# Channel and square sums in the free columns of finished PSUM banks, a reciprocal row in PSUM, and per-bank waits after the recurrence's sigmoids

### What is the reference?

```python
def layer_norm(x, g, b):
    mu = jnp.mean(x, axis=-1, keepdims=True)
    var = jnp.mean(jnp.square(x - mu), axis=-1, keepdims=True)
    return (x - mu) * lax.rsqrt(var + LN_EPS) * g + b

def token_mixer(u, ...):
    z = u @ w_in                                  # 1024 x 6144
    u_rnn, u_gelu, c_val, c_gate, z_ga, z_gb = jnp.split(z, SPLITS, axis=-1)
    h = rg_lru(causal_depthwise_conv(u_rnn, ...), ...)   # two sigmoids per channel block
    y_a = (h * jax.nn.gelu(u_gelu)) @ w_rnn_out
    c = causal_depthwise_conv(c_val * jax.nn.sigmoid(c_gate), ...)
    c = jax.nn.silu(layer_norm(c, conf_ln_g, conf_ln_b))
    y_b = c @ w_conf_out
    mixed = jax.nn.sigmoid(z_ga) * y_a + jax.nn.sigmoid(z_gb) * y_b
    return mixed @ w_out
```

### What was edited?

The channel sums move from ahead of chunk 45 (bank 2) to right behind chunk 44 into the columns 256 to 511 of its own bank 0, and the sums of squares from ahead of chunk 50 (bank 5) to right behind chunk 50 into the same columns of its bank 2. Both are announced by the chunk's own semaphore, and their readers wait for that. The waits for bank 2 and for its reader are dropped. The reciprocal of the layer norm's root is written to PSUM bank 6 and read from there by the two multiplications. The first z_ga chunks wait for the sigmoid that read their own bank, not for the fifteenth of sixteen.

```diff
--- before.py
+++ after.py
@@ -147,6 +147,7 @@
 GFIN_SLOT = 8
 HALVED = 2
 LRU_BANKS = 6
+MEAN_AFTER, SQUARES_AFTER = 2 * (K_GB + 2), 2 * (K_YA + 1)
 WLO_PARTS = 2
 
 
@@ -322,7 +323,6 @@
         dve_conv = sem("dve_conv")
         dve_tap = sem("dve_tap")
         dve_rtap = sem("dve_rtap")
-        pe_sum = sem("pe_sum")
         dve_cent = sem("dve_cent")
         dve_chunks = sem("dve_chunks")
         gp_chunks = sem("gp_chunks")
@@ -577,7 +577,7 @@
                 if k in (K_YB - 1, K_YB):
                     load_unit(2 * LOW + k - K_YB + 1)
                 if k == K_YB + 1:
-                    sp.wait_ge(pe_sum, 2)
+                    sp.wait_ge(pe_chunk, KC + SQUARES_AFTER + 1)
                     load_unit(2 * LOW + 2)
                 if k == K_WOUT - 1:
                     load_unit(2 * LOW + 3)
@@ -872,8 +872,8 @@
             take_gb(0)
             weight_hi(K_YA)
             take_gb(1)
-            act.wait_ge(pe_sum, 1)
-            act.activation(lnw[:, 0, :], ps[:, 2, 0:T], ACT.Copy, scale=1.0 / D).then_inc(act_mean, 1)
+            act.wait_ge(pe_chunk, KC + MEAN_AFTER + 1)
+            act.activation(lnw[:, 0, :], ps[:, MEAN_AFTER % 4, T:2 * T], ACT.Copy, scale=1.0 / D).then_inc(act_mean, 1)
             weight_hi(K_YA + 1)
             take_gb(2)
             for h, half in enumerate(C_HALVES):
@@ -884,8 +884,8 @@
                 act.activation(bufB[:, half, :], cpad[:, half, CONVW - 1:], ACT.Square).then_inc(act_sq, 1)
             weight_hi(K_YA + 2)
             take_gb(3)
-            act.wait_ge(pe_sum, 2)
-            act.activation(lnw[:, 2, :], ps[:, 5, 0:T], ACT.Sqrt, scale=1.0 / D, bias=stat[:, 20:21]).then_inc(act_sq, 1)
+            act.wait_ge(pe_chunk, KC + SQUARES_AFTER + 1)
+            act.activation(lnw[:, 2, :], ps[:, SQUARES_AFTER % 4, T:2 * T], ACT.Sqrt, scale=1.0 / D, bias=stat[:, 20:21]).then_inc(act_sq, 1)
             weight_hi(K_YA + 3)
             take_ya(0)
             weight_hi(K_YB)
@@ -1186,9 +1186,9 @@
             v.wait_ge(dve_squares, 2)
             v.tensor_tensor(bufB[:, 0:2, :], bufB[:, 0:2, :], bufB[:, 4:6, :], ALU.add).then_inc(dve_chunks, 1)
             v.wait_ge(act_sq, 3)
-            link(v.reciprocal(lnw[:, 0, :], lnw[:, 2, :]))
+            link(v.reciprocal(ps[:, 6, 0:T], lnw[:, 2, :]))
             for half in C_HALVES:
-                v.tensor_tensor(centred[:, half, :], centred[:, half, :], bcast(lnw[:, 0:1, :], 1, KC // 2), ALU.mult
+                v.tensor_tensor(centred[:, half, :], centred[:, half, :], bcast(ps[:, 6:7, 0:T], 1, KC // 2), ALU.mult
                                 ).then_inc(dve_norm, 1)
             for h, half in enumerate(C_HALVES):
                 operand_lo(4 + h, bufC_r[:, half, :], bufC[:, half, :], cpad_r[:, half, 0:T])
@@ -1537,7 +1537,7 @@
                 elif c % (KC // WLO_PARTS) == 0:
                     pe.wait_ge(gp_wlo, WLO_PARTS * POOL_LO.index(k) + c // (KC // WLO_PARTS) + 1)
 
-            def split_panel(k, x_hi, x_lo, before, operand=None):
+            def split_panel(k, x_hi, x_lo, before, operand=None, after=None):
 
                 w_hi, w_lo = slot_kn(ring_r, HI_SLOT + k % SEG), slot_kn(ring_r, MIX_SLOT + k % SEG)
 
@@ -1549,12 +1549,28 @@
                 for m in (2 * k, 2 * k + 1):
                     before(m)
                     cols = slice((m % 2) * P, (m % 2 + 1) * P)
-                    split_products(ps[:, m % 4, 0:T], lambda c: w_hi[:, c, cols], lambda c: w_lo[:, c, cols],
-                                   lambda c: x_hi[:, c, 0:T], lambda c: x_lo[:, c, 0:T],
-                                   before=(lambda c: first_use(k, c)) if m == 2 * k else None).then_inc(pe_chunk, 1)
+                    last = split_products(ps[:, m % 4, 0:T], lambda c: w_hi[:, c, cols], lambda c: w_lo[:, c, cols],
+                                          lambda c: x_hi[:, c, 0:T], lambda c: x_lo[:, c, 0:T],
+                                          before=(lambda c: first_use(k, c)) if m == 2 * k else None)
+                    if m == after:
+                        last = channel_sums(m)
+                    last.then_inc(pe_chunk, 1)
 
             def evac_bank(m):
                 pe.wait_ge(act_evac, KC + max(m - 3, 0))
+
+            def channel_sums(m):
+                if m == MEAN_AFTER:
+                    pe.wait_ge(gp_chunks, 2)
+                    pe.wait_ge(dve_conv, KC)
+                    parts = [lnw[:, 1, :], lnw[:, 2, :], cpad[:, 6, CONVW - 1:], cpad[:, 7, CONVW - 1:]]
+                else:
+                    pe.wait_ge(dve_chunks, 1)
+                    parts = [bufB[:, 0, :], bufB[:, 1, :]]
+                for i, part in enumerate(parts):
+                    last = pe.matmul(ps[:, m % 4, T:2 * T], ones[:, :], part, start=(i == 0), stop=(i == len(parts) - 1),
+                                     skip_group_check=True)
+                return last
 
             first_panel()
             parameter_columns()
@@ -1575,35 +1591,16 @@
                 pe.matmul(lru_bank(m), lruw[:, w, c, :], bufB[:, c, :], start=True, stop=True
                           ).then_inc(pe_lru, 1)
 
-            def channel_sums(bank, parts):
-                for i, part in enumerate(parts):
-                    last = pe.matmul(ps[:, bank, 0:T], ones[:, :], part, start=(i == 0), stop=(i == len(parts) - 1))
-                last.then_inc(pe_sum, 1)
-
             def ga_bank(m):
                 if m < 2 * K_GA + 4:
-                    pe.wait_ge(act_lru, max(2 * KC - 1, 2 * KC - 3 + m - 2 * K_GA))
+                    pe.wait_ge(act_lru, 2 * KC - 3 + m - 2 * K_GA)
                 else:
                     evac_bank(m)
-                if m == 2 * (K_GB + 2) + 1:
-                    evac_bank(m + 1)
-                    pe.wait_ge(gp_chunks, 2)
-                    pe.wait_ge(dve_conv, KC)
-                    channel_sums(2, [lnw[:, 1, :], lnw[:, 2, :], cpad[:, 6, CONVW - 1:], cpad[:, 7, CONVW - 1:]])
-                if m == 2 * (K_GB + 3):
-                    pe.wait_ge(act_mean, 1)
 
             for k in range(K_GA, K_YA):
-                split_panel(k, u_hi, u_lo, ga_bank)
-
-            def square_sums(m):
-                if m == 2 * (K_YA + 1):
-                    pe.wait_ge(dve_chunks, 1)
-                    channel_sums(5, [bufB[:, 0, :], bufB[:, 1, :]])
-                evac_bank(m)
-
+                split_panel(k, u_hi, u_lo, ga_bank, after=MEAN_AFTER)
             for k in range(K_YA, K_YB):
-                split_panel(k, bufA_r, bufG_r, square_sums, operand=4 + 1)
+                split_panel(k, bufA_r, bufG_r, evac_bank, operand=4 + 1, after=SQUARES_AFTER)
 
             def yb_bank(m):
                 m -= 2 * K_YB
```

### Where does the old version spend its time?

The page is one execution under the profiler, slowest core; times in us unless marked ns, Lnnn a source line. Parts: engine busy times, 40 slices in busy tenths (PEclk is TensorE's granted clock), DMA queues, the critical chain, the costliest instruction groups (busy, mean ns, idle before and its releaser), DMA issues.

```text
span 440.1 us, 9389 instructions
## 1 busy us (share of the span) xinstructions
PE 416.6 (95%) x3722; PEld 341.2 (78%) x3722; DVE 236.5 (54%) x527; ACT 202.0 (46%) x344; POOL 156.4 (36%) x97
## 2 busy tenths in 40 slices
PE   8999999999999999999999899969789999999992
PEld 8899999998999999999987556634555575565751
DVE  2989999999999977985365121111102111211115
ACT  7774556849987499466152313210302033032123
POOL 4299998885999959007100000000000000000001
PEclk9999999999999999999999999998969999999998
DMA  8996888863676398979996999999999999999972
GB/s 294 295 288 221 293 292 290 294 239 97 149 233 201 113 373 287 333 243 363 407 375 234 420 418 421 418 414 417 421 421 418 422 414 421 422 419 420 413 288 97
DMA packets 58770, 143.03 MB, mean 325 GB/s; under 512 B 5044, under 2 KB 43964, under 8 KB 47976
## 3 DMA queue, kind: packets, MB, share of 16 engines
q1 hardware_dynamic: 58712, 142.44, 85.4%
q10 hardware_dynamic: 16, 0.00, 0.0%
HBM read 141.39 MB, written 1.05 MB: 324 GB/s over the span
## 4 chain that ended last, share of the span: by engine, by line
PE 51%; DVE 35%; DMA 4%; ACT 4%; SPq 2%; issue 2%; POOLq 0%; POOL 0%; ACTq 0%; DVEq 0%
DVE ps L1120 21%; PE ps L1767 14%; PE ps L1728 8%; PE ps L1827 6%; PE ps L1519 5%; PE ps L1520 5%; PE ps L1521 5%; DMA ring<-in_w_up 4%; PE ps L1700 3%; PE ps L1470 3%; DVE ps L1133 1%; ACT xslot L949 1%; SPq L537 1%; DVE cpad L1179 1%; DVE ps L1168 1%
## 5 line engine op out<-in xcount | busy, mean ns | idle before, releaser
L701 POOL TENSOR_TENSOR ring_r<-ring,ring_r 128x1024 fp32r<-128x1024 f32 x58 | 147.6, 2575 | 48.1 <-ACT ring_r L754 47.9
L1519 PE MATMUL ps<-u_hi,ring_r 128*128 128x256 f32 x368 | 102.2, 278 | 0.9 <-ACT bufC L842 0.5
L1520 PE MATMUL ps<-u_lo,ring_r 128*128 128x256 f32 x368 | 101.6, 276 | 0.0
L1521 PE MATMUL ps<-u_hi,ring_r 128*128 128x256 f32 x368 | 101.6, 276 | 0.0
L1120 DVE SCALAR_TENSOR_TENSOR ps<-cpad,par,ps 128x256 f32<-128x256 f32 x232 | 92.1, 482 | 1.1 <-ACT ps L787 1.1
L707 POOL TENSOR_TENSOR hres<-xslot,ring 128x512 f32<-128x512 f32 x1 | 1.3, 1269 | 223.7 <-ACT xslot L1008 223.7
L754 ACT ACTIVATE ring_r<-ring 128x2048 fp32r<-128x2048 f32 x34 | 65.3, 1920 | 11.3 <-DMA ring<-in_w_in 6.1
L1519 PEld LDWEIGHTS ps<-u_hi,ring_r 128*128 128x128 f32 x368 | 69.1, 188 | 1.7 <-ACT bufC L842 0.9
L1520 PEld LDWEIGHTS ps<-u_lo,ring_r 128*128 128x128 f32 x368 | 69.1, 188 | 0.0
L1521 PEld LDWEIGHTS ps<-u_hi,ring_r 128*128 128x128 f32 x368 | 69.1, 188 | 0.0
L1384 DVE SCALAR_TENSOR_TENSOR y_lo<-ps,wslot,y_hi 128x1024 fp32r<-128x1024 f32 x9 | 11.6, 1283 | 72.4 <-ACT y_hi L945 72.4
(11 more groups left out here) (285 smaller groups left out, 704.5 us busy)
## 6 DMA issues: line engine op xcount, KB each, us to landing
ring<-in_w_in SPq DMA_DIRECT2D x22, 1024.0 KB, 5.4
ring<-in_w_gate SPq DMA_DIRECT2D x16, 1024.0 KB, 12.3
ring_high<-in_w_gate SPq DMA_DIRECT2D x16, 1024.0 KB, 23.2
ring<-in_w_up SPq DMA_DIRECT2D x16, 1024.0 KB, 16.3
ring<-in_w_down SPq DMA_DIRECT2D x12, 1024.0 KB, 18.8
ring<-in_w_down SPq DMA_DIRECT2D x20, 512.0 KB, 13.1
extra<-in_w_up SPq DMA_DIRECT2D x8, 1024.0 KB, 25.7
ring<-in_w_rnn_out SPq DMA_DIRECT2D x4, 1024.0 KB, 5.0
```

Source lines behind the costliest of these rows:

```text
L701: gp.tensor_tensor(ring_r[:, MIX_SLOT + k % SEG, cols], ring[:, MIX_SLOT + k % SEG, cols], ring_r[:, HI_SLOT + k % SEG, cols].bitcast(F32) ...
L1519: pe.matmul(dst, w_hi(k), x_hi(k), start=(k == 0), stop=False)
L1520: pe.matmul(dst, w_hi(k), x_lo(k), start=False, stop=False)
L1521: last = pe.matmul(dst, w_lo(k), x_hi(k), start=False, stop=(k == KC - 1))
```

### How fast was the old version?

| | |
|---|---|
| median of three runs | 443.56 us (442.14 to 444.78) |
| the profiled execution's own time | 442.92 us |
| its span in the profile | 440.1 us |
| TensorE matmul busy | 416.6 us (95%) |
| VectorE busy | 236.5 us (54%) |
| ScalarE busy | 202.0 us (46%) |
| GpSimd busy | 156.4 us (36%) |
| HBM read | 141.39 MB, 324 GB/s over the span |

### What was expected?

TensorE was taken to set the pace, busy almost without a break from 107 to 205 us. 443.56 - 1.5 (three waits) + 0.1 (what y_b still waits) = about 442.2 us, range 440.8 to 443.6.

### Did it help?

The kernel needs nearly the same time, 0.46% more.

The changed kernel took 446.47 us (median of 21 runs), the kernel before 444.74 us in the same sessions: a ratio of 1.0046 with a 95% interval of 1.0023 to 1.0068, or about 2.0 us slower. The forecast was 442.2 us against 443.56, 0.3% faster. The profiled execution of the changed kernel took 444.68 us, with a span of 442.8 us. Each ratio here is formed from the fast runs of both kernels alone, so it need not be the quotient of the medians beside it.

The account below looks back on a forecast made before the run.

Parts of the forecast that it names:

- The gain on which the forecast rested: On TensorE's path from 107 to 205 us: three waits go, 1.5 us off, and most of it stays.
- Three waits go, that is 1.5 us off TensorE's path: TensorE's waits for the recurrence's sigmoids (0.5 us), a bank ahead of the channel sums (0.4), the added squares (0.6) vanish.
- The sums end near 160.5 us and the root hardly moves: Layer norm: moved sums slip from 159.6 to about 160.5 us, but the root waited for its table until 160.57 us.
- The norm's two products lose 2.6 us with the reciprocal in PSUM, and the last low part of y_b's operand takes 1.2 us: Ahead of y_b's second half: products 2.6 us shorter from 5.12; last low part 1.2 instead of 3.09 us, ending near 175.3.
- The forecast's last term: At y_b: 0.1 us that it still waits, added back to the forecast time.
- y_b waits the gain away: Slower case at y_b: GpSimd no sooner, last low part stays 3.09 us, root slips; about 0.6 us more, 444.2 us.
- The relaxed sigmoid wait: At the recurrence's end: each gate chunk asks only for the sigmoid that read its own bank, removing a 0.5 us wait.

### Why was the prediction wrong?

- **The main cause.** The gain on which the forecast rested was not there to be had, and the change moved the sums of squares from a time in which TensorE had to wait anyway onto its path. Chunk 50 of the projections (the third of y_a's eight) goes to PSUM bank 2, which ScalarE empties only after the squares, themselves behind VectorE's long chain, and a weight conversion. Before, the bank came free at 159.0 us; TensorE waited 0.6 us for the squares, summed them for 0.8 us, and started chunk 50 at 159.2 us, so that nearly all of this lay in the shadow of the bank. In the changed kernel it waits 1.3 us for the bank, starts chunk 50 at 159.5 us, which is 0.1 us earlier than before counted from the recurrence's first matmul, and then does the sums: 0.9 to 1.0 us more on the path. With the sums left behind chunk 50 but the bank emptied early the kernel's ratio to before was 0.9946 (0.9916 to 0.9975), against 1.0046 (1.0023 to 1.0068) of the changed kernel: the wait for the bank is what stood between the change and its gain. (In its trace the matmuls of the routing came 3.4 us earlier than in the changed kernel's first: 1.5 us by the earlier start of chunk 50, 1.6 us by a shorter spacing of the matmuls, of which below, and 0.3 us that stood at the recurrence already.) The sums' place was tested twice. With them and the wait for the recurrence's fifteenth sigmoid put back the ratio was 0.9965, and with that wait alone put back 1.0028; with the sums alone put back it was 0.9998. Both point the same way, by 0.5 to 0.6%, but in the first pair's traces about 1.6 of 2.4 us are that longer spacing and about 1.0 us the sums.
- **"Three waits go, that is 1.5 us off TensorE's path": the step that failed.** The waits did go, all three. They were added up as if TensorE set its own pace there. But four traces of kernels with the moved sums (three of the changed kernel, one with the sigmoid's wait back) waited 1.28, 1.30, 1.72 and 1.93 us for bank 2 and started chunk 50 between 159.31 and 159.50 us all the same: what TensorE gains earlier becomes a longer wait. A fifth, 2.9 us late already at the recurrence, waited 0.44 us. Of the 1.5 us, 0.1 us was left at chunk 50. The wait for the bank didn't show in the trace before, since the bank came free 0.2 us ahead of the end of TensorE's other work. With the bank emptied early chunk 50 did start 1.5 us earlier than in the changed kernel, counted from the recurrence.
- **"The sums end near 160.5 us and the root hardly moves": wrong, by the same oversight.** It took chunk 50 to start near 157 us (160.5 less 2.7 for the chunk and 0.8 for the sums). In the changed kernel chunk 50 started at 159.50 us, the sums at 162.35 us, and the root, the layer norm's square root, at 163.41 instead of 160.59 us.
- **"The norm's two products lose 2.6 us with the reciprocal in PSUM, and the last low part of y_b's operand takes 1.2 us": right in size.** 5.12 became 2.35 us (2.8 us less) and 3.09 became 1.22 us. The Trainium skill, page "SBUF — State Buffer", section "Who interferes with whom", says that a VectorE instruction with two SBUF inputs contends with a GpSimd instruction that reads SBUF. The trace agrees: beside a busy GpSimd the products took 1.77 and 3.43 us with both operands in SBUF and 1.22 us each with one in PSUM, and of the two equal low parts, both with two SBUF operands, the one beside GpSimd took 3.23 us and the one after it had finished 1.22 us. Where the root was on time, with the sums put back, the last low part ended at 175.46 us, next to the 175.3 forecast. In the changed kernel it ended at 177.93 us, and y_b's second half, due about 178.8 us, no longer waited for it. The forecast's last term, 0.1 us that y_b still waits, has no row behind it: a low part that ends at 175.3 us lies ahead of a TensorE that comes at 177.2 - 1.5 = 175.7 us.
- **The way to a slower kernel that was considered, "y_b waits the gain away": the wrong mechanism.** The loss arose ahead of y_b, and y_b waited for nothing that the trace shows.
- **A term that the sum lacked: the spacing of the matmuls.** Behind the squares' sums the fp32r matmuls of 256 columns started 117.9 ns apart in all three traces of the changed kernel and 113.3 ns in one of the two of the kernel before, 1.6 to 1.8 us over the stretch. Counted from the recurrence's first matmul to those of the routing, the changed kernel's first trace is 2.25 us longer than the first of before: 1.0 us for the sums and 1.6 us for the spacing, less 0.1 us at chunk 50 and 0.2 us that y_b no longer waits. Against the second of before, which had the longer spacing itself, it is 0.6 us longer. The measured 2.0 us lie between. How often each kernel falls into the longer spacing isn't known from so few traces, so this share is bounded, not settled.
- **The relaxed sigmoid wait** removed its pause of 0.5 us as forecast, and in the changed kernel it gave nothing: the spacing of 117.9 ns behind the recurrence took it back in five of seven traces without the pause, and the wait for bank 2 would have swallowed it in any case, as the 1.93 us of the kernel with this wait back show. Alone on the kernel before it gave a ratio of 0.9952 (0.9916 to 0.9989), which its own trace doesn't explain.

### What carries over to other kernels?

Before adding up waits that a change removes, look at each place for the resource that the next instruction needs besides, here a PSUM bank, and for when its owner lets it go: here the bank came free 0.2 us before the work ahead of it had ended, and of a gain forecast at 1.5 us that left 0.1 us. Work done in the shadow of a wait is free, and moving it behind the wait costs its full length, here 0.9 to 1.0 us; free the resource first: here one evacuation moved up in ScalarE's order took the changed kernel from 1.0046 to 0.9946. What that move alone gives on the kernel before was not run. Where two kernels differ by less than half a per cent, compare the spacing of equal matmuls stretch by stretch before a difference is laid to the schedule.

### What did the runs show of the hardware that was not expected?

- Back-to-back fp32r matmuls of 128x256, each with its weight load, have two spacings at a granted clock of 1.00: 113.3 and 117.9 ns. One holds for tens of microseconds, and the changes seen stood where the stream is broken: at the fp32 sums, at a pause, in one trace at a single stall near 122 us (in two others a stall at the same place left it as it was). The cause is not known. One execution had the slow one from 26 to 144 us. The same kernel showed both in the same stretch. A pause of 0.66 us put behind the sums was followed by the fast one, in one trace. With the pause at the recurrence's end the stretch behind it was fast in four of four traces with a stream at 113.3 ns before it; without the pause it was slow in all or part of it in five of seven (one of them was slow before it already).
- The Trainium skill, page "TensorE: Matmul & The Clock Gate", section "Back-to-back issue gap", has a gap of 262 cycles for isolated matmuls of 256 columns and says that in a stream of weight loads and matmuls both set the spacing. At 2.4 GHz the 262 cycles are an estimate of 109.2 ns. The stream measured here was slower than that at either spacing, 113.3 and 117.9 ns.
- After a wait of 1.8 us for the squares, and 0.9 us of sums, TensorE ran 3 us at a granted clock of 0.50 in one trace, which cost 1.4 us; after waits of 1.72 and 1.93 us for bank 2 in two other traces it stayed at 1.00. There an earlier arrival only lengthened the wait, and the time came out worse.
